# Source rows of the mLSTM heads spread by transfers, and the prompt state built from turned features

**Trace summary.** One profiled execution on the slowest core, in us unless ns is written; L12 is line 12 of the kernel. 1 busy time (PEld: TensorE's weight loads), 2 busy tenths in 40 slices (PEclk: granted clock), 3 DMA queues, 4 the chain that ended last, 5 costly groups with the idle time before them and its releaser, 6 DMA issues.

```text
span 1017.5 us, 15282 instructions; the slowest of 8 cores (1011.9 to 1017.5 us)
## 1 busy us (share of the span) xinstructions
PE 974.4 (96%) x6316; PEld 697.4 (69%) x6316; DVE 676.3 (66%) x861; ACT 511.8 (50%) x644; POOL 115.1 (11%) x108
## 2 busy tenths in 40 slices
PE   8899998999999999999999999999999999999994
PEld 6898888999667988887685565555555555444452
DVE  5776677222565368852431888889988988777774
ACT  6524442221434351421311758777877876666662
POOL 2210001343330034420010000000000000000000
PEclk9999999999999999997999999999999999999998
DMA  9455555678795267767876889999999999999992
GB/s 270 151 146 159 172 164 121 188 206 224 209 309 170 60 217 220 224 211 269 276 235 200 283 270 318 341 316 341 320 339 326 330 326 334 334 325 343 324 336 102
DMA packets 68831, 254.70 MB, mean 250 GB/s; under 512 B 8233, under 2 KB 8342, under 8 KB 68054
## 3 DMA queue, kind: packets, MB, share of 16 engines
q1 hardware_dynamic: 57434, 212.24, 65.0%
q0 software_dynamic: 11328, 41.48, 13.9%
HBM read 251.14 MB, written 2.45 MB: 249 GB/s over the span
## 4 chain that ended last, share of the span: by engine, by line
PE 67%; DMA 16%; DVE 10%; ACT 3%; issue 2%; SPq 1%; POOL 0%; DVEq 0%; ACTq 0%
PE bank L110 18%; PE bank L112 17%; PE bank L111 17%; DMA zone_a<-in_w_down 6%; DVE w_lo L1091 5%; DMA w_raw<-in_w_down 4%; PE bank L983 3%; ACT w_hi L1633 2%; DMA og<-in_w_down 2%; DMA work<-in_w_down 2%; DMA w_raw<-in_w_in 2%; PE bank L618 2%; PE bank L574 2%; PE bank L998 1%; DMA mix<-in_cache_k,page_idx 1%
## 5 line engine op out<-in xcount | busy, mean ns | idle before, releaser
L1633 ACT ACTIVATE w_hi<-w_raw 128x1024 fp32r<-128x1024 f32 x142 | 150.2, 1058 | 194.4 <-PE bank L112 181.5
L110 PE MATMUL bank<-x_hi,w_lo 128*128 128x268 f32 (+1 forms) x832 | 244.3, 294 | 2.9 <-DVE w_lo L1091 1.6
L112 PE MATMUL bank<-x_hi,w_hi 128*128 128x268 f32 (+1 forms) x832 | 239.0, 287 | 0.0
L111 PE MATMUL bank<-x_lo,w_hi 128*128 128x268 f32 (+1 forms) x832 | 238.3, 286 | 0.0
L1091 DVE TENSOR_TENSOR w_lo<-w_raw,w_hi 128x1024 fp32r<-128x1024 f32 x142 | 173.0, 1223 | 92.3 <-ACT w_hi L1633 91.0
L1091 DVE TENSOR_TENSOR w_lo<-zone_a,w_hi 128x1024 fp32r<-128x1024 f32 x135 | 164.2, 1223 | 47.4 <-ACT w_hi L1633 32.7
L1633 ACT ACTIVATE w_hi<-zone_a 128x1024 fp32r<-128x1024 f32 x135 | 142.4, 1059 | 64.6 <-PE bank L112 31.4
L110 PEld LDWEIGHTS bank<-x_hi,w_lo 128*128 128x128 f32 (+1 forms) x832 | 154.6, 186 | 23.2 <-issue 16.3
L111 PEld LDWEIGHTS bank<-x_lo,w_hi 128*128 128x128 f32 (+1 forms) x832 | 154.5, 186 | 0.6
L112 PEld LDWEIGHTS bank<-x_hi,w_hi 128*128 128x128 f32 (+1 forms) x832 | 154.6, 186 | 0.3
L110 PE MATMUL bank<-w_hi,mix_t_lo 128*68 128x512 f32 x320 | 128.5, 401 | 5.1 <-DVE w_lo L1091 2.8
(11 more groups left out here) (376 smaller groups left out, 1173.9 us busy)
## 6 DMA issues: line engine op xcount, KB each, us to landing
zone_a<-in_w_down SPq DMA_DIRECT2D x59, 512.0 KB, 18.7
zone_a<-in_w_up SPq DMA_DIRECT2D x58, 512.0 KB, 14.0
w_raw<-in_w_in SPq DMA_DIRECT2D x48, 512.0 KB, 4.8
w_raw<-in_w_mem SPq DMA_DIRECT2D x33, 512.0 KB, 4.6
w_raw<-in_w_up SPq DMA_DIRECT2D x28, 512.0 KB, 13.4
w_raw<-in_w_down SPq DMA_DIRECT2D x28, 512.0 KB, 18.9
pages<-in_w_up SPq DMA_DIRECT2D x21, 512.0 KB, 14.2
pages<-in_w_down SPq DMA_DIRECT2D x21, 512.0 KB, 18.9
```

The costliest lines, as they stand in the source:

```text
L110: nc.tensor.matmul(out, llo, rhi, start=first, stop=False)
L111: nc.tensor.matmul(out, lhi, rlo, start=False, stop=False)
L112: return nc.tensor.matmul(out, lhi, rhi, start=False, stop=last)
L1633: A(whi[:, s % SPLIT, :], slot, ACT.Copy).then_inc(hi_made, 1)
```

**Starting point.**

| what | value |
|---|---|
| median of three runs (lowest to highest) | 1023.7 us (1022.82 to 1026.27) |
| the profiled execution's own time | 1019.31 us |
| its span on the slowest core, core 1 | 1017.5 us |
| PE, DVE, ACT busy | 96%, 66%, 50% |
| chain that ended last: PE, DMA, DVE | 67%, 16%, 10% |
| picks in the chain, first and last (L837) | 1.05 us at 459.78, 1.04 us at 484.78 |
| second products of the queries (L889), in the chain at 486.83 | 3.52 us |
| output projection starts | about 558 us |
| first long transfer in the chain (w_raw<-in_w_down) | 18.94 us at 851.24 |

**Task.**

```python
q = einsum("bthd,hde->bthe", ua, w_qm)
k = einsum("bthd,hde->bthe", ua, w_km) * HEAD_DIM_M ** -0.5
...
b = cumsum(lf); d = where(causal, b[t] - b[s] + i_[s], -inf)      # i_[s] - b[s]: the "source row" of a head
s = einsum("bthd,bshd->bhts", q, k) * exp(d - m)
...
C = w_c * C0 + einsum("bhs,bshd,bshe->bhde", w_s, k, v)           # prompt state
n = w_c * n0 + einsum("bhs,bshd->bhd", w_s, k)
```

**Patch.** TensorE's four picks are dropped. GpSimd issues four transfers within SBUF, which write each source row to 68 partitions of `sd`; VectorE then adds the mask in place, in one operation for a head instead of two, after all four have landed. For the prompt state, TensorE turns the features of the core's head (10 turns) instead of multiplying them by the key weights; VectorE scales them as it scaled the key rows; the sum over positions gives `u_state`, which ScalarE copies out of PSUM, and four products with the key weights, placed after the first head's scores, give the state.

```diff
+        u_state = view(zone_a, VAT + 2 * HM * MD + HM * T + 2 * HALF_HEAD, 2, HALF_HEAD)
...
             pool.wait_ge(g_turned, 1)
+            for h in range(HM):
+                pool.dma_start(sd[:, h, :], src[h:h + 1, :].rearrange("p (o t) -> p o t", o=1).to_broadcast([1, NO, T])).then_inc(spread_in, 16)
             pool.dma_start(wkm, a["w_km"]).then_inc(wkm_in, 16)
...
-            def pick_head(h):
-
-                if h:
-                    pe.wait_ge(masked, 2 * h)
-                else:
-                    pe.wait_ge(u_out, 3 * HA)
-                for b, (lo, hi) in zip(bank[2:4], halves):
-                    last = mm(b[0:NO, 0:HALF], pick[:, h, :], src[:, lo:hi], start=True, stop=True)
-                last.then_inc(picked, 1)
-
             value_pages(PAIRS - 2)
             pe.wait_ge(u_out, 3 * (HA - 1))
             column_chunk(VS0, 0, bank[0:2])
-            pick_head(0)
             value_pages(PAIRS - 1)
             column_chunk(VS0 + 1, 1, bank[0:2])
-            pick_head(1)
...
-            pick_head(2)
...
-            pe.wait_ge(wkm_in, 16)
             for t in range(TILES):
...
                 for d in range(2):
-                    last = mm(b[0:n_keys, at:at + MD], ua[:, d, t * P:t * P + n_keys], wkm[:, d, :],
-                              start=(d == 0), stop=(d == 1))
+                    last = turn(b[0:n_keys, at + d * P:at + (d + 1) * P], ua[:, d, t * P:t * P + n_keys], ident)
                 if t in (1, 3, 4):
                     last.then_inc(km_ready, 1)
-            pick_head(3)
             select(0)
...
             def head_scores(h):
 
                 if h < 2:
-                    pe.wait_ge(masked, 2 * HM)
+                    pe.wait_ge(masked, HM)
                     pe.wait_ge(qp_out, 2)
...
             head_scores(0)
             select(1)
+
+            pe.wait_ge(wkm_in, 16)
+            pe.wait_ge(c_made, 1)
+            for e in range(2):
+                for d in range(2):
+                    last = mm(bank[4][:, e * HALF_HEAD:(e + 1) * HALF_HEAD], wkm[:, d, e * P:(e + 1) * P], u_state[:, d, :],
+                              start=(d == 0), stop=(d == 1))
+            last.then_inc(c_ready, 1)
             head_scores(1)
...
             def mask_scores(h):
 
-                dve.wait_ge(picked, h + 1)
-                for b, (a0, a1) in zip(bank[2:4], halves):
-                    V.tensor_tensor(sd[:, h, a0:a1], b[0:NO, 0:HALF], table[0:NO, a0:a1], ALU.add).then_inc(masked, 1)
+                dve.wait_ge(spread_in, 16 * HM)
+                V.tensor_tensor(sd[:, h, :], sd[:, h, :], table[0:NO, :], ALU.add).then_inc(masked, 1)
...
             act.wait_ge(c_ready, 1)
-            A(c_prompt, bank[4][:, 0:2 * HALF_HEAD].rearrange("p (e n) -> p e n", n=HALF_HEAD), ACT.Copy).then_inc(c_made, 1)
+            state = bank[4][:, 0:2 * HALF_HEAD].rearrange("p (e n) -> p e n", n=HALF_HEAD)
+            A(u_state, state, ACT.Copy).then_inc(c_made, 1)
             selected_out(1)
+            act.wait_ge(c_ready, 2)
+            A(c_prompt, state, ACT.Copy).then_inc(c_made, 1)
```

More of the change, by code:

```diff
@@ L282, in build @@
         wqm_in, wkm_in, wkmt_in, c0_in = sem("wqm_in"), sem("wkm_in"), sem("wkmt_in"), sem("c0_in")
-        picked, masked, decayed, query, query_out, km_ready, km_out, qp_out = (sem(f"m_{n}") for n in (
-            "picked", "masked", "decayed", "query", "query_out", "km_ready", "km_out", "qp_out"))
+        spread_in, masked, decayed, query, query_out, km_ready, km_out, qp_out = (sem(f"m_{n}") for n in (
+            "spread_in", "masked", "decayed", "query", "query_out", "km_ready", "km_out", "qp_out"))
         numbed, num_out, c_ready, c_made, ks_ready, ks_out, ks_made = (sem(f"m_{n}") for n in (
@@ L509, in _ @@
             arows = mixn[0:NO, 0:AW]
-            pool.wait_ge(c_made, 1)
+            pool.wait_ge(c_made, 2)
             pool.dma_start(o["c_p"], c_prompt).then_inc(c_stored, 16)
@@ L517, in _ @@
             pool.dma_start(xo, a["x_own"]).then_inc(rows_in, 16)
-            pool.wait_ge(c_made, 1 + 2 * HM)
+            pool.wait_ge(c_made, 2 + 2 * HM)
             pool.dma_start(o["c_s"], c0).then_inc(c_stored, 16)
@@ L919, in turn_scores @@
                 if h == 0:
-                    pe.wait_ge(c_made, 1)
+                    pe.wait_ge(c_made, 2)
                 for t in range(TILES):
@@ L1033, in _ @@
                     elif n >= 2:
-                        pe.wait_ge(c_made, n)
+                        pe.wait_ge(c_made, n + 1)
                     mm(b[:, 0:MD], k_s[:, cs], v_s[:, n // 2 * MD:(n // 2 + 1) * MD], start=True, stop=True)
@@ L1047, in _ @@
                     if g == 0 and r in (4, 6):
-                        pe.wait_ge(c_made, 1 + 2 * HM)
+                        pe.wait_ge(c_made, 2 + 2 * HM)
                         turn_x(r // 2)
@@ L1584, in _ @@
                     n = r - STATE_AT
-                    dve.wait_ge(c_ready, n + 2)
+                    dve.wait_ge(c_ready, n + 3)
                     V.scalar_tensor_tensor(c0[:, n, :], c0[:, n, :], wc_b[:, n // 2:n // 2 + 1], bank[4 + n % 2][:, 0:ME],
@@ L1821, in raise_head @@
             def raise_head(h):
-                act.wait_ge(masked, 2 * h + 2)
+                act.wait_ge(masked, h + 1)
                 A(sd[:, h, :], sd[:, h, :], ACT.Exp, bias=own_cols[:, 0, h:h + 1]).then_inc(decayed, 1)
```

**Forecast.** TensorE was taken to set the pace where the change acts; -5.1 (picks) - 4.4 (key rows to turns) + 1.2 (added products) + 0.4 (wait) = -7.9 us gave 1015.9 us, range 1012.5 to 1021.5.

**Outcome.** Run time went up by 2.3%.

The changed kernel took 1048.3 us (median of five runs) where the kernel before took 1026.27 in the same rounds: a ratio of 1.023, 95% interval 1.0203 to 1.0257. It is slower by about 23 us. The span of core 5, the slowest, was 1045.7 us; the same core had 1013.8 us before. (The traced execution of the kernel before took 1019.31 us, 7 less than its median of 1026.27, so spans read from the two traces differ by more than the times do.)

What follows compares the result with a forecast made beforehand.

Steps and rivals of the forecast that it cites:

- the landing of the spread rows: GpSimd's transfers into sd: issued at about 459 us, there by 467, priced from a small store landing in 6.0 us.
- The key weights behind them: Loads queued behind the spread rows: claimed to be wanted later than before the change; no cost was given.
- The way to a slower end: VectorE stands at the first mask, TensorE waits some 10 us: about 1027 us; slower by over 0.3% had chance 0.06.
- The savings: TensorE's stretch from the last value projection to the rows' products: -5.1 - 4.4 + 1.2 + 0.4 = -7.9 us.
- picks and key rows removed: On TensorE: four picks, together 5.1 us, dropped; key rows of 6.80 us replaced by turns, 4.4 less.
- a short wait added: Wait for the copy that frees the bank of turned values, less hidden than before: 0.4 us.
- the turns: Ten turns of the features on TensorE in place of the key rows: about 2.4 us.
- The four products added: Four TensorE products of 129 columns, eight passes: about 1.2 us.
- TensorE was the pace here: From the last value projection to the rows' products TensorE sets the pace; from 485 us no transfer in the chain.
- what is gained or lost here reaches the end: Later transfers, saturated from about 700 us, use buffers freed by TensorE, so the whole stream moves up; if swallowed, 1023.

**Why the prediction was wrong.**

**The main cause.** The four transfers that put a source row on 68 partitions all read one partition of SBUF, and did so at 25 GB/s: 0.58 MB took 23.4 us, with the DMA engines busy (share 0.80) while the whole core moved 49 GB/s, 247 before. The same amount read from 68 partitions (the fast transfers, below) was in place 5.1 us after the first issue, and the whole kernel then ran at 0.9944 of the time of the kernel before; with one HBM row read 68 times each transfer landed in 2.5 to 6.8 us, which gave 0.9942. (Both carried other data than the source rows.) With the spreads as they are the ratio is 1.023, and with the spreads alone, without the state part, 1.0238. So the whole loss, and all of the 29 us between the two ways of reading (1.023 less 0.9944, of 1023), is the source of these transfers.

**The step that failed** was the landing of the spread rows: "Issued at about 459 us they should be there by 467". It was priced by a store of 24 KB which lands in 6.0 us but reads 128 partitions; the bytes of a transfer and its queue were looked at, not where it reads. Issued from 461.2 us on, the last row landed at 484.6, 23.4 us later.

**The key weights behind them.** I said that the key weights queued behind the spreads were wanted later than before. That holds for w_km; its transpose, next in the same queue, was read from 482 us on before the change and would be from 474 on with fast transfers, and landed 37.7 us after issue in place of 6.4. With the masks moved behind everything that TensorE needs early the kernel stayed at 1.0244; with both loads of weights ahead of the spreads as well it came down to 1.0043. So with the masks out of the way the harm went mostly through what was queued behind; in the changed kernel itself the masks held TensorE first, for 13.4 us.

**The way to a slower end** was named rightly in kind, VectorE held at the first mask with later work behind it, and given 10 us; any slower end had 6 chances in 100. That wait was 13.4 us, then came 8.6 us for the transposed weights, and then the granted clock: after TensorE had idled from 474 us it was 0.50 until about 516, and two groups of products took 12.35 us in place of 6.38. The 1027 us named for it cover a third of the way from the 1015.9 predicted to the 1048.3 measured.

**The savings**, summed to -7.9 us (picks and key rows removed, turns, four products and a short wait added), were mis-sized too, by reading a slow core; the prediction noticed this and left the sum as it was. The durations came from core 1, whose clock was at 0.67 there: a pick at 1.98 us, key rows at 6.80. Core 5 at full clock shows four picks of 1.05 and key rows of 4.43. The removed work is then 8.6 us and not 11.9; the turns cost 0.60 + 0.88 us and a wait of 1.4 us for the copy of turned values, put at 0.4, stands between them. The four products added took 0.89 us, put at 1.2. The sum measured with fast transfers is -5.4 us from the first pick to the rows' products and -5.7 in the time.

**What held**: before the change TensorE was the pace here, and what is gained or lost here reaches the end although transfers are saturated later. The rows' products began 27.9 us later on core 5 and its span grew by 31.9, of which 4 us are not accounted for; with fast transfers the stretch up to them was about 5.4 us shorter and the time fell by 5.7.

**The state part** (the kernel after with the four picks put back) brings 1.2 us on a core at full clock, but alone it ended at 1.0034, with three of eight cores at a low clock for part of the stretch (0.50 to 0.59 of full from 485 to 500 us). Whether its order makes that drop likelier is open: with fast transfers in place of the picks the same order kept full clock in this stretch on all eight cores of one profile.

**What to carry to other kernels.**

Before replacing a product that spreads a row over partitions by a transfer within the chip, ask from how many partitions it reads: one partition as the source here gave 25 GB/s and 23.4 us, 68 partitions gave as many bytes in 5.1 us, and HBM as the source did nearly as well. A slow transfer costs twice, by its own landing and by everything that is queued behind it, and here it also held up another engine's issues for 11 us, so look up who issues next on that queue and when that is wanted. And take durations from a core whose granted clock is full.

**What the runs showed of the hardware.**

While four transfers read rows that lie on partitions 0 to 3, the DMA engines counted as busy (share 0.80) and moved 49 GB/s in all. The last of the four landed 21.8 to 21.9 us after its issue on all eight cores. The loads of 1 MB behind them in GpSimd's queue took 24.9 and 37.7 us, 6.3 and 6.4 before. They held back another engine's queue too: the issue of four small loads by SyncE, which wait for nothing that the spreads write, took 13.31 us on core 5 and ended at 484.2, as the last spread row landed; before it took 1.98 (start us, us, after and before), and with the fast transfers from 68 partitions 2.39.

```profile
470.85 13.31 SPq L415 DMA_DIRECT2D zone_b<-in_x_tail  x4
...
469.50 1.98 SPq L414 DMA_DIRECT2D zone_b<-in_x_tail  x4
```

The loads of the next weights on that queue were then issued from 484.2 us on in place of 471.5.

On the rate, the Trainium skill, page "SBUF — State Buffer", section "Door 1: The DMA port swizzle", says that partitions 0 to 3 are served by one port of 16, and gives 27.6 GB/s measured for a transfer that touches only these; by that, an estimate for 0.58 MB is 21 us. The trace agrees: 25 GB/s, 23.4 us. The runs do not tell whether one partition or one port is the limit, as all four source rows lie within partitions 0 to 3.

The clock: TensorE, idle but for short work from 474 to 502 us, was granted 0.50 and had full speed again only at about 516 us. The Trainium skill, page "TensorE: Matmul & The Clock Gate", section "What's actually happening", calls 1.2 GHz the idle state and 2.4 GHz the busy one; the trace agrees with both levels. But idleness is not needed for the fall: with the state part alone, core 7 fell within 472 to 474 us with TensorE counted busy for 2.00 of 2.00 us and no wait since 456 us, and core 1 of the kernel before fell within the same 2 us, as busy (0.61 of full clock). Nor does a short wait always bring it: with the state part alone, cores 0 and 4 fell right behind a wait of 1.0 us, and cores 3, 5 and 6 kept 1.00 behind the same wait.
